# Moving gathered expert rows and small loads between the stages of a two-block fp32 transformer kernel

**Profile.** The page is one execution under the profiler, slowest core; times in us unless marked ns, Lnnn a source line. Parts: engine busy times, 40 slices in busy tenths (PEclk is TensorE's granted clock), DMA queues, the critical chain, the costliest instruction groups (busy, mean ns, idle before and its releaser), DMA issues.

```text
span 2950.7 us, 20955 instructions
## 1 busy us (share of the span) xinstructions
PE 2315.3 (78%) x7823; PEld 1372.4 (47%) x7823; DVE 1812.1 (61%) x1931; ACT 818.9 (28%) x1099; POOL 716.5 (24%) x522
## 2 busy tenths in 40 slices
PE   8989999989888888688998888877976003777775
PEld 6877777867763335233333335565432001222222
DVE  6868888876777627433333334487376997444445
ACT  5767777766561112100000001222110001000100
POOL 0000000000001116111111111276125387454553
PEclk9999999989999999899999999856999556999998
DMA  7969999996478999999999999788989899999998
GB/s 279 352 233 360 365 357 370 366 318 236 150 300 330 390 375 374 422 422 421 421 422 422 421 405 382 285 335 339 419 336 417 313 410 422 422 422 422 421 422 335
DMA packets 160160, 1077.78 MB, mean 365 GB/s; under 512 B 17323, under 2 KB 25675, under 8 KB 32316
## 3 DMA queue, kind: packets, MB, share of 16 engines
q1 hardware_dynamic: 86124, 539.30, 47.1%
q0 software_dynamic: 73936, 537.17, 44.8%
HBM read 1074.25 MB, written 2.15 MB: 365 GB/s over the span
## 4 chain that ended last, share of the span: by engine, by line
DMA 45%; PE 26%; DVE 15%; ACT 6%; issue 5%; POOL 3%; SPq 0%; DVEq 0%; ACTq 0%
DMA ring<-in_weights_dram 22%; PE ps L613 13%; DMA row<-in_peer_v_dram,expert 9%; DMA kv_mem<-in_weights_dram 7%; DVE w_lo L1454 5%; PE ps L1047 4%; DMA ring<-in_peer_v_dram,expert 4%; ACT w_hi L1061 3%; PE ps L599 3%; DVE resid L1609 3%; POOL row L2092 2%; DMA row<-in_peer_u_dram,expert 2%; DMA resid<-in_weights_dram 2%; PE ps L604 1%; DVE row L1583 1%
## 5 line engine op out<-in xcount | busy, mean ns | idle before, releaser
L1583 DVE CUSTOM_DVE_ANT_0 row<-row,xn 128x2048 f32<-128x2048 f32 x215 | 490.5, 2289 | 512.6 <-PE ps L613 345.0
L2092 POOL DMA_INDIRECT row<-in_peer_u_dram,expert x215 | 268.7, 1250 | 1511.9 <-DVE expert L1571 881.6
L613 PE MATMUL ps<-ring,act 128*128 128x512 f32 (+2 forms) x1040 | 465.0, 597 | 59.8 <-DMA ring<-in_weights_dram 59.1
L1454 DVE TENSOR_TENSOR w_lo<-ring,w_hi 128x2048 fp32r<-128x2048 f32 (+2 forms) x196 | 435.9, 2227 | 119.9 <-ACT w_hi L1061 95.8
L2092 POOL DMA_INDIRECT row<-in_peer_v_dram,expert x201 | 307.3, 1529 | 533.9 <-DVE resid L1609 341.3
L1609 DVE SCALAR_TENSOR_TENSOR resid<-row,route,resid 128x2048 f32<-128x2048 f32 x132 | 310.0, 2349 | 206.1 <-PE ps L613 136.6
L1061 ACT ACTIVATE w_hi<-ring 128x2048 fp32r<-128x2048 f32 (+2 forms) x196 | 366.1, 1868 | 178.9 <-DMA ring<-in_weights_dram 141.0
L1047 PE MATMUL ps<-row,act 128*128 128x512 f32 x552 | 259.7, 614 | 99.9 <-DMA row<-in_peer_v_dram,expert 98.0
L613 PEld LDWEIGHTS ps<-ring,act 128*128 128x128 f32 x1040 | 194.7, 193 | 306.0 <-issue 216.7
L1047 PE MATMUL ps<-ring,act 128*128 128x512 f32 x296 | 140.8, 620 | 246.3 <-ACT act L1174 199.6
L599 PE MATMUL ps<-w_hi,act_hi 128*128 128x512 f32 (+1 forms) x736 | 208.7, 405 | 24.9 <-ACT w_hi L1061 12.1
(11 more groups left out here) (223 smaller groups left out, 2584.4 us busy)
## 6 DMA issues: line engine op xcount, KB each, us to landing
ring<-in_weights_dram SPq DMA_DIRECT2D x334, 1024.0 KB, 7.5
resid<-in_weights_dram SPq DMA_DIRECT2D x56, 1024.0 KB, 7.1
kv_mem<-in_weights_dram SPq DMA_DIRECT2D x56, 1024.0 KB, 24.5
work<-in_weights_dram SPq DMA_DIRECT2D x22, 1024.0 KB, 23.9
hid<-in_weights_dram SPq DMA_DIRECT2D x12, 1024.0 KB, 10.5
ring<-in_weights_dram SPq DMA_DIRECT2D x14, 816.0 KB, 8.6
kv_mem<-bias_rows SPq DMA_DIRECT2D x4, 1024.0 KB, 14.5
row<-in_peer_u_dram,expert POOLq DMA_INDIRECT x215, 13.0
```

What stands on the lines that cost most here:

```text
L613: mm = e.matmul(ps[bank][:, :m], x[:, k, :], landed(n)[:, at + c:at + c + m], start=begin, stop=ends and k == ks[-1][0], **nochk)
L1454: e.tensor_tensor(unit(w_lo, n), landed(n), unit(w_hi, n).bitcast(F32), ALU.subtract).then_inc(*lo_split.tick(n))
L1583: e.tensor_tensor_reduce(out=row[:, :], in0=row[:, :], in1=xn[:, :], scale=1.0, scalar=0.0, op0=ALU.mult, op1=ALU.add, accum_out=hidden[:, ...
L2092: e.indirect_dma_start(rows[s][:, :], None, tables[which], bass.IndirectOffsetOnAxis(ap=expert[:, t, j:j + 1], axis=0)).then_inc(row_in[s] ...
```

**Starting point.**

| | us |
|---|---|
| three runs, median (lowest to highest) | 2947.99 (2935.59 to 2948.99) |
| the profiled execution | 2952.58 |
| span of its profile | 2950.7 |
| first pass, about | 0 to 885 |
| second pass: `qkv` and attention, about | 885 to 1150 |
| `wo` and MLP | 1150 to 1753 |
| `kv`, `kvb`, `q2` | 1753 to 1893 |
| mixer steps | 1893 to 2054 |
| `mix`, `wq` | 2054 to 2180 |
| rest of PEER, output | 2180 to 2951 |

**Reference program.**

```python
h = x + stick_breaking_attention(rms_norm(x), w_qkv, ...)           # 16 heads of 128
h = h + square(relu(rms_norm(h) @ mlp_w_in)) @ mlp_w_out            # 2048 -> 8192 -> 2048
h = h + hybrid_mixer(rmsnorm(h), w_in, ...)                         # bias by bucketed distance, 24 units of scores
def peer(xn, wq, subkeys, u, v):                                    # on h after the mixer
    idx, gate = top 16 of 16 x 16 candidates, in each of 8 heads    # 128 rows for every token
    h = gelu(einsum('cd,chkd->chk', xc, u[ic]))                     # 128 dots with gathered rows of u
    return einsum('chkd,chk->cd', v[ic], gc * h)                    # weighted sum of gathered rows of v
out = rmsnorm(h + peer(rmsnorm(h), ...))
```

**Modification.**

`slot_steps`: in `in` and `out` panels DVE takes 3 rows per eight units (before 5), in `wo` 4 (before 8), in `q2` 8 (before 4), and 3 per mixer step (before 2). `PE_TILES`: of the first tile all 32 rows 96 to 127 go to TensorE (before the 16 odd ones); of the second tile rows 125 and 127 as well. `row_order`: the last 18 rows of `v` of the first tile alternate with the first 18 of `u` of the second. Bias flips of the second half come one per mixer step (before four at a time). The tables `cmp_w1_*` are packed on the host so that a partition's 8 KB lie together, and are loaded in front of `in` 1 instead of `kv`, in both passes; the first pass's four bias loads move into `in` 2 to 5; the load of a gain moves from `mix` 1 to the second pass's `qkv` 0. On DVE, routing of heads 0 to 3 comes before `plain_x`, and at the start the scaling of `qk_gain` behind the first split. The end adds TensorE's banks, squares and stores piece by piece.

```diff
@@ slot_steps
                 if name[0] in ("in", "out"):
-                    slot_steps[name, u] = int(u % 2 or u == 4)
-                elif name[0] == "wo":
+                    slot_steps[name, u] = int(u in (1, 4, 6))
+                elif name[0] == "q2":
                     slot_steps[name, u] = 1
                 else:
                     slot_steps[name, u] = (u % 2) if name != ("qkv", 0) or u > 2 else 0
...
-                slot_steps.update({("mixer", n): 2 for n in range(len(UNIT_LIST[1]))})
+                slot_steps.update({("mixer", n): 3 for n in range(len(UNIT_LIST[1]))})
...
-        AHEAD = HS + 8
-        PE_TILES = [[j for j in range(96, SLOTS) if j % 2], [j for j in range(SLOTS - 4) if j < SLOTS - AHEAD or j % 2]]
+        AHEAD, IN_TURNS = HS + 8, 18
+        PE_TILES = [list(range(96, SLOTS)), [j for j in range(SLOTS) if j < SLOTS - AHEAD or j % 2]]
...
-        row_order = [(t, which, j) for t in range(TT) for which, j in slot_order[t]]
+        first_rows, second_rows = ([(t, which, j) for which, j in slot_order[t]] for t in range(TT))
+        row_order = first_rows[:-IN_TURNS] + [row for pair in zip(second_rows, first_rows[-IN_TURNS:]) for row in pair]
+        row_order += second_rows[IN_TURNS:]
@@ tensor, mixer steps (the same on scalar with bias_in_place)
-                    if t and (g, i) == (1, 4):
-                        for j in range(4):
-                            turn_bias(1, j)
-                    if t and (g, i) == (2, 2):
-                        for j in range(4, 8):
-                            turn_bias(1, j)
+                    if t and g == 1 and i >= 4:
+                        turn_bias(1, i - 4)
+                    if t and g == 2 and 2 <= i < 6:
+                        turn_bias(1, i + 2)
@@ scalar, the end
+            def last_square():
+                for b in range(4):
+                    cols = slice(b * BANK, (b + 1) * BANK)
+                    q.wait_ge(*added_row.at(("banks", 1, b)))
+                    e.activation(out_rows[1][:, cols], resid[:, 1, cols], ACT.Square, accum_out=ss[:, b:b + 1]).then_inc(
+                        *out_squared.tick((1, b)))
+                root(("out", 1), rs[:, 1:2], ms[:, 1:2], D)
@@ vector
-                            plain_x(0)
                             route_steps(0, SLOTS)
+                            plain_x(0)
...
+                    low_group("n1", 0, 0)
+                    split(0)
                     q.wait_ge(qk_in, 32)
                     e.scalar_tensor_tensor(qk_gain[:, 0:1], qk_gain[:, 0:1], scale1, qk_gain[:, 1:2], ALU.mult,
                                            ALU.mult).then_inc(*started.tick("qk"))
-                    low_group("n1", 0, 0)
-                    split(0)
...
-                e.scalar_tensor_tensor(out_rows[t], resid[:, t, :], rs[:, t:t + 1], gain, ALU.mult,
-                                       ALU.mult).then_inc(*out_made.tick(t))
+                for half in range(2):
+                    cols = slice(half * PANEL, (half + 1) * PANEL)
+                    e.scalar_tensor_tensor(out_rows[t][:, cols], resid[:, t, cols], rs[:, t:t + 1], gain[:, cols], ALU.mult,
+                                           ALU.mult).then_inc(*out_made.tick((t, half)))
...
-                if (which, j) == (0, 24):
+                if (which, j) == (0, 32):
                     add_banks(0)
...
-                if (which, j) == (1, SLOTS - 4):
-                    add_banks(1)
+            add_banks(1)
@@ sync
-                q.wait_ge(*(stick_o.at((1, NG[1] - 1)) if t else hid_lo_in.at((0, NH - 1, 1))))
+                q.wait_ge(*stick_o.at((t, NG[t] - 1)))
                 for i, name in enumerate(("cmp_w1_k_2", "cmp_w1_v_2")):
-                    e.dma_start(w1[:, i, :, :], ins[name][0].rearrange("(k p) h -> p k h", p=P)).then_inc(w1_in, 16)
+                    e.dma_start(w1[:, i, :, :].rearrange("p k h -> p (k h)"), ins[name]).then_inc(w1_in, 16)
...
-                if u == 0 and name == ("kv",):
+                if u == 0 and name == ("in", 1):
                     load_w1(t)
-                if u == RING and name == ("kv",):
-                    q.wait_ge(*used(t, ("out", NH - 1)))
-                    for i in range(2 if t else 4):
-                        load_bias(t, i)
+                if t == 0 and u == 0 and name[0] == "in" and 2 <= name[1] < 6:
+                    load_bias(0, name[1] - 2)
+                if t and u == RING and name == ("kv",):
+                    q.wait_ge(*used(1, ("out", NH - 1)))
+                    for i in range(2):
+                        load_bias(1, i)
```

More of the change, by code:

```diff
@@ L297, in build @@
         scale1 = float(P) ** -0.5
-        square = region(0, 2, BANK)
+        square = region(4096, 2, BANK)
         q2_t = region(0, HEADS2, P)
@@ L409, in build @@
         gated, diag_made, pe_added = signal("gated"), signal("diag_made"), signal("pe_added")
+        bank_summed = signal("bank_summed")
         dotted, gelu_made, added_row = signal("dotted"), signal("gelu_made"), signal("added_row")
@@ L506, in build @@
             if name == ("q2", 1):
-                slot_steps.update({("mixer", n): 2 for n in range(len(UNIT_LIST[1]))})
+                slot_steps.update({("mixer", n): 3 for n in range(len(UNIT_LIST[1]))})
         made = np.cumsum(list(slot_steps.values()))
         DOTTED_AT = [list(slot_steps)[int(np.argmax(made >= (half + 1) * HS))] for half in range(2)]
-        AHEAD = HS + 8
-        PE_TILES = [[j for j in range(96, SLOTS) if j % 2], [j for j in range(SLOTS - 4) if j < SLOTS - AHEAD or j % 2]]
+        AHEAD, IN_TURNS = HS + 8, 18
+        PE_TILES = [list(range(96, SLOTS)), [j for j in range(SLOTS) if j < SLOTS - AHEAD or j % 2]]
         diag = [act32[:, k, :] for k in range(DK)]
         PE_BANKS = [(0, 1, 2, 3), (4, 5, 6, 7)]
-        LAST_ADDED = [("banks", 0, 3), (1, SLOTS - 1)]
+        LAST_ADDED = [("banks", t, 3) for t in range(TT)]
         def diag_no(t, j):
@@ L1048, in tensor @@
                                       start=j == PE_TILES[t][0], stop=j == PE_TILES[t][-1], **nochk)
+                        if j == PE_TILES[t][-1] and b < 3:
+                            mm.then_inc(*bank_summed.tick((t, b)))
                     mm.then_inc(*pe_added.tick((t, j)))
@@ L1395, in forward @@
                     g, i = divmod(n, PER_A[t])
[L1396 to L1401, removed]
+                    if t and g == 1 and i >= 4:
+                        bias_in_place(1, i - 4)
+                    if t and g == 2 and 2 <= i < 6:
+                        bias_in_place(1, i + 2)
                 if t:
@@ L1441, in scalar @@
             diagonals(1, [j for j in PE_TILES[1] if j >= HS - 8])
-            out_square(1)
+            last_square()
         def vector(e):
@@ L1613, in add_banks @@
             def add_banks(t):
[L1615 removed]
                 q.wait_ge(*added_row.at(added[t]))
                 for b, bank in enumerate(PE_BANKS[t]):
+                    q.wait_ge(*(bank_summed.at((t, b)) if b < 3 else pe_added.at((t, PE_TILES[t][-1]))))
                     at = resid[:, t, b * BANK:(b + 1) * BANK]
@@ L1656, in first_panel @@
                         if u == 0:
+                            route_steps(0, SLOTS)
                             plain_x(0)
-                            route_steps(0, SLOTS)
                 def bias_tables():
@@ L2064, in vector @@
                     final(0)
-                if (which, j) == (1, SLOTS - 4):
-                    add_banks(1)
+            add_banks(1)
+            q.wait_ge(*out_squared.at((1, 3)))
+            e.tensor_reduce(ms[:, 1:2], ss, AX.X, ALU.add).then_inc(*mean_made.tick(("out", 1)))
             final(1)
@@ L2134, in before @@
                         load_bias(1, 2 + g)
-                if u == 0 and name == ("mix", 1):
-                    q.wait_ge(*u_maxed.at((t, len(UNIT_LIST[t]) - 1, last_unit[t])))
-                    if t:
+                if t and u == 0 and name in (("qkv", 0), ("mix", 1)):
+                    of = int(name[0] == "mix")
+                    q.wait_ge(*u_maxed.at((of, len(UNIT_LIST[of]) - 1, last_unit[of])))
+                    if of:
                         q.wait_ge(*xn_made.at(0))
-                    e.dma_start(gain, spread(ins["ffn_norm_2"])).then_inc(gain_in[t], 16)
+                    e.dma_start(gain, spread(ins["ffn_norm_2"])).then_inc(gain_in[of], 16)
             names = [name for name, *_ in panels_of]
@@ L2170, in sync @@
             for t in range(TT):
-                q.wait_ge(*out_made.at(t))
-                e.dma_start(out[0, t * P:(t + 1) * P, :], out_rows[t]).then_inc(stored_out[t], 16)
+                for half in range(2):
+                    cols = slice(half * PANEL, (half + 1) * PANEL)
+                    q.wait_ge(*out_made.at((t, half)))
+                    e.dma_start(out[0, t * P:(t + 1) * P, cols], out_rows[t][:, cols]).then_inc(stored_out[t], 16)
             for t in range(TT):
```

(4 more changed lines are left out.)

**Forecast.** It took DMA bytes at 421 to 422 GB/s to bound `wo` and MLP, with idle DMA time elsewhere. Terms -78 - 7 + 47 + 30 - 5 - 10 = -23 against 2952.58 gave 2929.6, 2925 for the median; range 2895 to 2950.

**After the run.** The kernel now needs 1.0% less time.

The changed kernel takes 2916.7 us in the median (2906.3 to 2932.6), before 2949.1 in the same measurement: a ratio of 0.9898 (0.9877 to 0.9919), 32 us less. The forecast was 2925. The profiled execution took 2925.4 us, with a span of 2923.6 against 2950.7, 27 us less; the spread of a kernel's runs is as large as that, so I read stages and not whole spans.

The account below looks back on a forecast made before the run.

Parts of the forecast that it names:

- likeliest case: Whole kernel: the forecast itself, 2925 us within 2910 to 2938, given a chance of 0.55.
- `wo` and MLP: Second pass: 40 rows fewer on DVE make TensorE the limit instead of bytes; -78 us (-85.5 to -58).
- `kv` to `q2`: TensorE's wait of 9.30 and SP's table issue of 20.68 go, 8 more rows cost bytes; -7 us (-15 to 0).
- Mixer: A third row per step adds 57.7, single flips take off 12.9, late rows add 2; +47 us (+42 to +66).
- After the pass: Some 295 rows follow: 733.1 us of bytes plus 34 lost, 767 instead of 737.6; +30 us (+10 to +45).
- end: Last rows go through TensorE; add, square, scale and store work in pieces; -5 us (-8 to -2).
- pace of 3.58: After the pass: DVE's first nine rows took 32.18/9 = 3.58 us each, since route steps lie between them.
- The seam: After the pass: the old loss, with 3 free buffers in a row, is in the 24.4 us and goes.
- First pass: Waits behind `qk_gain` and before `kv` shrink, with smaller loads and later `plain_x`; -10 us (-16 to +3).
- POOL: Rival, mixer: three gathers of 2.85 + 0.3 make a step 9.45 us, the mixer 227; 2944 us, chance 0.16.
- Dry buffers: Rival, mixer: five row buffers run dry, decisive from a landing of about 11.5 us; 2971 us, chance 0.12.
- 27 us that I had to spare: New mixer: bytes need 181 of 208 us, so the DMA engines still have 27 us to spare.

Follow-up runs that it names:

- rows_back: The changed kernel with DVE taking rows at the same steps as before in MLP, `wo`, `q2` and mixer; 2907.7 us, ratio 0.9862 to the kernel before.
- seam_back: The changed kernel with TensorE taking only the first tile's 16 odd rows 97 to 127 of `v`, and no turns between tiles; 2930.9 us, ratio 0.9934.
- wo_q2: The changed kernel with MLP and mixer rows put back as before, keeping the new rows in `wo` and `q2`; 2892.8 us, ratio 0.9807.
- wo_q2_left13: As wo_q2, with 4 instead of 5 rows per `out` panel, so 13 rows are left for DVE after the pass; 2905.9 us, ratio 0.9865.

**Why the prediction was right, and where its steps were not.**

The forecast of 2925 with a range of 2895 to 2950 held 2916.7, and its likeliest case came true. Measured stage by stage in the profiled executions, its steps sum to -27 where it had -23. That it is so close is partly luck: the stages up to `q2` came out 6 better than forecast and the rest of PEER 5.5 better, and against that 6.6 of the first pass did not show.

- **`wo` and MLP, `kv` to `q2`: -78 and -7.** From the last `qkv` eviction to the last sums of the MLP it is 82.4 less, and from there to the end of `q2` 8.9 less. The reason for the first was right: TensorE became the limit, and a pair came to 55.8 of the 55.0 and 54.7 that were worked out. I allowed for more gaps than there were.
- **The cause given for -7 was wrong.** The tables and SP's 20.68 us cost nothing where they were; moved, the tables cost TensorE 4 us in the MLP. The wait went because the MLP was no longer limited by bytes, and the rows that came into `q2` found room.
- **Mixer: +47.** E grew by 48.1. Taken one after the other the two terms were about right: the flips took off 12.9 to 13.5 beside two rows, and 24 rows with no stop left cost 61, against the 57.7 and the 2 for late rows. What I missed is that the parts depend on their order: with the stops still there the same rows cost 55, and beside the rows the flips are worth 7. The sum does not depend on the order.
- **After the pass: +30, end -5.** F grew by 19.5. In the prediction's own measure, the 217th gather comes at 2135.10 and the 512th at 2895.03: 759.9 us in place of 767, so 26.8 over the bytes and not 34, and +22.3 for the +30. In rows_back, with five rows left, the same measure gives 722.1 us for 287 rows, 8.9 over the bytes. How the loss divides was wrong, too. I gave 14 to the thirteen rows and 17 to TensorE's block; windows of the changed kernel give 53 × (1 - 234/422) = 24 for the first and 44 × (1 - 345/422) = 8 for the second (windows count bytes that move in them and not issues, so the two need not add up to the 26.8):

```profile
2133.00:2186.00 53.00, 12.78 (x42) 6.57 (x42) 51.54 (x79) 7.75 (x22) 13.39 (x12) 0.65 0.67 234
2186.00:2230.00 44.00, 41.64 (x98) 18.24 (x97) 3.52 (x8) 4.82 (x12) 15.38 (x16) 1.00 0.91 345
```

The pace of 3.58 was a slip: from the first to the ninth start there are eight steps, so 32.18/8 = 4.02. Over the thirteen rows of the changed kernel it is 51.0/12 = 4.2. The end gave 2.8 from the last gather on (31.3 to 28.6), where I had 5.
- **The seam was priced at nothing.** With TensorE's 16 rows and no turns, my sum for seam_back came to the same 34 us of loss. The runs show 14 us beside the new rows and 19 beside the old ones.
- **First pass: -10.** The two waits that I named are gone. DVE's first split starts at 11.04 us instead of 15.75, and the first split of `kv` follows without the wait of 6.42:

```profile
11.04 2.29 DVE L1465 TENSOR_TENSOR w_lo<-ring,w_hi 128x2048 fp32r<-128x2048 f32 x1 [2.08 <-ACT w_hi L1065]
...
616.05 1.85 DVE L1465 TENSOR_TENSOR w_lo<-ring,w_hi 128x1632 fp32r<-128x1632 f32 x1
```

But A gave -3.4 in a scatter of 24, so what this is worth stays open.
- **The rivals.** *POOL.* It held each gather for 165.08/71 = 2.3 us in the mixer, no longer than with two rows a step (2.44), and the steps of 9.4 did not come. But it had no rest in the steady steps:

```profile
1859.52 2.85 POOL L2106 DMA_INDIRECT row<-in_peer_v_dram,expert  x1 [0.30 <-issue]
1862.67 2.15 POOL L2106 DMA_INDIRECT row<-in_peer_v_dram,expert  x1 [0.30 <-issue]
1865.12 2.15 POOL L2106 DMA_INDIRECT row<-in_peer_v_dram,expert  x1 [0.30 <-issue]
1867.58 2.85 POOL L2106 DMA_INDIRECT row<-in_peer_v_dram,expert  x1 [0.30 <-issue]
```

Three gathers take 8.06 us there, as much as three rows and the maxima on DVE. The two are level, and the trace does not say that only one of them sets the step. The Trainium skill (page "SBUF — State Buffer", section "SBUF: two separate sides") names the DVE instructions that can shut GpSimd out: those in a 2-port mode, and those with two SBUF inputs against a GpSimd instruction that reads SBUF. The trace agrees as far as the 2.3 beside DVE's rows against 0.94 goes; that a gather is such an instruction no run here shows.

*Dry buffers.* They ran dry for a microsecond here and there: a gather landed after 8.7 us in the new mixer (median, 1805 to 2005) against 7.3, and 11.5 was the point where this would have decided.

```profile
row<-in_peer_v_dram,expert POOLq DMA_INDIRECT x70, 8.7
```

What I did not see is that the sum was made of a loss and of several gains. Between wo_q2 and the changed kernel, 32 rows leave the MLP and 24 go to the mixer and 8 behind the pass: B to D -68, E +60, F +39, and 24 us more by the medians. The prediction's own terms (-78 for 40 rows, +57.7, +19.9) already said about zero; the rest is what thirteen rows do after the pass. The gains are eight rows from `wo` to `q2` (15), flips (15 where no third row covers them), seam (19), the end (about 3, by the trace alone). Less the loss of 24 that makes 28 of the 32, if the parts add; the few that are left lie within the scatter of A.

The idle DMA time of the mixer was also read from a mean. In its steady steps before, with two rows each, the DMA engines were already taken for 0.97 of the time:

```profile
1893.00:1903.00 10.00, 4.40 (x36) 4.05 (x36) 6.59 (x13) 3.42 (x9) 3.00 (x1) 0.99 0.13 52
1903.00:1948.00 45.00, 33.03 (x162) 30.03 (x162) 43.85 (x58) 12.71 (x41) 40.08 (x17) 0.61 0.97 370
...
1972.00:1985.00 13.00, 11.48 (x53) 8.40 (x52) 6.48 (x8) 3.37 (x8) 4.85 (x3) 0.64 0.65 249
```

The 319 GB/s and 0.84 of the whole stage come from its first 10 us, at 0.13, and from the stops for the flips, at 0.65 around the first. A third row in a step made it 8.06 us in place of 5.61, so it cost 2.45, about the 2.485 of its bytes in a full stage. The 27 us that I had to spare in the new mixer were not there: its share is 0.97 at 378 GB/s.

**What to carry to other kernels.**

A row of work that is moved between two stages gains only the idle time that it finds; price it at both ends, at the rate of the engine that limits each, and move it last. Read idle time in the steady part of a stage and not from its mean. Before moving much, look for the stage where a resource is free: here eight rows into `q2` cost nothing that shows and saved 16 us. Undo each part of a change by itself, and beside the other parts, since two edits that use the same idle time are worth something else together than alone.

**What was not expected of the hardware.**

The first 1,100 us of the same program took 1080.8 to 1104.7 us in different executions. The slowest and the fastest of them differ from 350 to 600 us, where the clock is 1.00 in both: wo_q2 moved 367 GB/s there and wo_q2_left13 382, with the DMA share at 0.96 and 0.98 and TensorE busy for 244 and 249 of 250 us. Four per cent of 250 us are 10 of the 24.

```profile
350.00:600.00 250.00, 244.32 (x1069) 193.75 (x1067) 202.28 (x98) 180.70 (x118) 0.00 (x0) 1.00 0.96 367
```

```profile
350.00:600.00 250.00, 249.26 (x1119) 205.06 (x1118) 211.49 (x103) 189.66 (x125) 0.00 (x0) 1.00 0.98 382
```

What sets this rate in an execution was not found out.
